# A layer's four latent input steps become one step with six of block 0's expert heads, and the first latent attention carries two instead of four

## The edit

`step_inputs` takes the place of a layer's four calls of `step_input` for the latent blocks. It runs the four blocks one after the other inside one step, with no barrier between them, and carries six expert heads on the 8-slot ring; block n's part of the 256ths is the n-th quarter. The inputs of the next block are loaded and transposed while the block before it ends, into a second `hT` and with rope tables that lie in tiles idle at this time. Its first latent attention carries the other two heads, with the same shares as it had with four. Weights, cached keys and the arithmetic are the same.

```diff
@@ -68,6 +68,7 @@
     4: (7, (14, 36, 44, 52), (20, 24, 24, 24, 20)),
+    2: (7, (14, 36, 44, 52), (20, 24, 24, 24, 20)),
 }
@@ -121,7 +122,7 @@
     def target(self, share):
 
-        return min(len(self.order), len(self.order) * share // 256)
+        return min(len(self.order), int(len(self.order) * share) // 256)
@@ -1160,6 +1161,317 @@
+        zr2 = toep[:, 0:1, 0:6 * HD].rearrange("p h n -> p (h n)")
+        ropeB2 = band[:, 0:6 * HD]
+        toep_flat = toep[:, :, :].rearrange("p h n -> p (h n)")
+        hT2 = toep_flat[:, 512:512 + D].rearrange("p (k n) -> p k n", k=KD)
+        rope_rest = toep_flat[:, 512 + D:512 + D + 2 * ROPE_COLS]
+        rope_tabs = [(t[:, 0:2 * ROPE], t[:, 2 * ROPE:ROPE_COLS])
+                     for t in (rope_t, rope_rest[:, 0:ROPE_COLS], rope_rest[:, ROPE_COLS:2 * ROPE_COLS])]
+        rope_tabs.append((toep_flat[:, 6 * HD:6 * HD + 2 * ROPE], band[:, 6 * HD:8 * HD]))
+        def step_inputs(L, E):
+            hTs = [hT[:, :, :], hT2]
+            c0, c1 = CTX * P, (CTX + 1) * P
+            def of(n):
+                return lambda share: (256 * n + share) / NLAT
+            def slot(n):
+                return slice((n + 1) * P, (n + 2) * P)
+            def act_spilled(n, parts):
+                return 3 * n + parts + (n > 0)
...
+                    for n in range(NLAT):
+                        if n + 1 < NLAT:
+                            sp.wait_ge(xT_done, n + 1)
+                            sp.dma_start(xs[:, :], of_block(x_in[L], n + 2)).then_inc(x_loaded, 16)
+                        sp.wait_ge(spilled, act_spilled(n, 3))
+                        sp.wait_ge(mix_used, n + 1)
+                        sp.dma_start(spill_dram[n + 1, :, 0:SP_C], spill[:, 0:SP_C]).then_inc(stored, 16)
+                        sp.dma_start(spill_dram[n + 1, 0:CH, SP_C:SP_COLS], spill[0:CH, SP_C:SP_COLS]).then_inc(stored, 16)
+                    sp.wait_ge(kv_sb, 16 * (H + 4))
+                    sp.wait_ge(stored, 32 * NLAT)
+                @block.tensor
+                def _(pe):
+                    rows_all = experts_tensor(pe, E)
+                    def transposes(n):
+                        pe.wait_ge(x_loaded, 16 * (n + 1))
+                        for k in range(KD):
+                            last = pe.transpose(ps[:, 4 * 512 + k * P:4 * 512 + (k + 1) * P], xs[:, k * P:(k + 1) * P], ident[:, :])
+                        last.then_inc(xT_done, 1)
+                    transposes(0)
+                    for n in range(NLAT):
+                        share = of(n)
+                        pe.wait_ge(hT_sb, n + 1)
+                        if n:
+                            pe.wait_ge(up_sb, n)
+                        rows_all(share(16))
+                        for i, c in enumerate(IN_ORDER):
+                            width = min(PIECE, IN_COLS - c * PIECE)
+                            if n == 0:
+                                if c in AHEAD:
+                                    pe.wait_ge(w_in_ahead[c], ahead[c])
+                                else:
+                                    pe.wait_ge(piece_in[c], 16)
+                            elif i == 3:
+                                pe.wait_ge(spilled, act_spilled(n, 0))
+                            elif n == 1 and i == 0:
+                                pe.wait_ge(spilled, act_spilled(1, 0))
+                            for k in range(KD):
+                                last = pe.matmul(bank(c, width), hTs[n % 2][:, k, :], w_in[c][:, k, :], start=(k == 0), stop=(k == KD - 1))
+                            last.then_inc(z_done, 1)
+                            rows_all(share(16 + 32 * (i + 1)))
+                            if i == 3:
+                                pe.wait_ge(latent_n, 2 * n + 2)
+                                pe.wait_ge(rope_done, 2 * n + 1)
+                                for k in range(2):
+                                    pe.transpose(bank(5)[:, k * P:(k + 1) * P], cqn[:, k * P:(k + 1) * P], ident[:, :])
+                                pe.transpose(bank(5)[:, 2 * P:3 * P], ckvn, ident[:, :])
+                                pe.transpose(bank(5, parts=CH)[:, 3 * P:4 * P], kr, ident[:, :]).then_inc(latent_T, 1)
+                        if n == 0:
+                            pe.wait_ge(loaded, 16 * 7)
+                        pe.wait_ge(latent_sb, n + 1)
+                        pe.wait_ge(z_act, 2 * n + 1)
+                        pe.wait_ge(z_dve, 2 * n + 2)
+                        for k in range(2):
+                            pe.matmul(bank(2, H * CH), cqT[:, k, :], w_uq[:, k, :], start=(k == 0), stop=(k == 1))
+                        for h in range(H):
+                            pe.matmul(bank(3, parts=NOPE)[:, h * P:(h + 1) * P], w_ukv[:, h, 0:NOPE], ckvT, start=True, stop=True)
+                        pe.matmul(bank(4, GW).rearrange("p (h n) -> p h n", h=H), ckvT, w_ukv[:, :, NOPE:NOPE + VD],
+                                  start=True, stop=True).then_inc(up_done, 1)
+                        pe.wait_ge(rope_done, 2 * n + 2)
+                        for g in range(3):
+                            last = pe.transpose(bank(5)[:, g * P:(g + 1) * P], zr2[:, g * P:(g + 1) * P], ident[:, :])
+                        last.then_inc(qkD_T, 1)
...
+                        if n + 1 < NLAT:
+                            pe.wait_ge(spilled, act_spilled(n, 1))
+                            transposes(n + 1)
+                        rows_all(share(224))
+                        pe.wait_ge(qc_roped, n + 1)
+                        pe.wait_ge(mix_used, n + 1)
+                        for h in range(H):
+                            last = pe.transpose(bank(0, parts=CH)[:, h * P:(h + 1) * P], qc[:, h * CH:(h + 1) * CH], ident[:, :])
+                        last.then_inc(qcT_done, 1)
...
+                    rows_all(256)
+                @block.scalar
+                def _(act):
+                    rows_all = experts_scalar(act, E)
+                    for n in range(NLAT):
+                        share = of(n)
+                        rows_all(share(80))
+                        act.wait_ge(z_done, 5 * n + 2)
+                        if n:
+                            act.wait_ge(rope_done, 2 * n)
+                        act.copy(z[:, 1536:2048], bank(3)).then_inc(z_act, 1)
+                        rows_all(share(144))
...
+                    for n in range(NLAT):
+                        share = of(n)
+                        tab = rope_tabs[n]
+                        rows_all(share(96))
+                        pool.wait_ge(var_done, 2 * n + 1)
+                        pool.tensor_tensor(rstd[:, 1:3], ve[:, 1:3], neg_half[:, 0:2], ALU.pow).then_inc(rstd_done, 1)
+                        pool.wait_ge(z_act, 2 * n + 1)
+                        if n == 0:
+                            pool.wait_ge(loaded2, 32 * NLAT)
+                        else:
+                            pool.wait_ge(latent_T, n)
+                            pool.wait_ge(qkD_T, n)
+                        rope(tab[0], kr[:, NOPE:CH], z[:, C_C + QR + KVR:C_D], 1, CH, ROPE // 2, 0).then_inc(rope_done, 1)
+                        pool.wait_ge(rope_done, 2 * n + 1)
+                        pool.wait_ge(z_dve, 2 * n + 2)
+                        rope(tab[1], zr2, z[:, C_D:C_D + 6 * HD], 6, HD, HD // 2, 0).then_inc(rope_done, 1)
+                        pool.wait_ge(rope_done, 2 * n + 2)
+                        rows_all(share(144))
+                        pool.wait_ge(var_done, 2 * n + 2)
+                        pool.tensor_tensor(rstd[:, 0:1], ve[:, 0:1], neg_half[:, 0:1], ALU.pow).then_inc(rstd_done, 1)
+                        rows_all(share(176))
+                        pool.wait_ge(up_sb, n + 1)
+                        rope(tab[0], qc, qc, H, CH, ROPE // 2, NOPE).then_inc(qc_roped, 1)
+                        pool.wait_ge(qc_roped, n + 1)
+                    finish()
...
+                    def normed(n):
+                        dve.wait_ge(xT_done, n + 1)
+                        for k in range(KD):
+                            last = dve.tensor_scalar(hTs[n % 2][:, k, :], ps[:, 4 * 512 + k * P:4 * 512 + (k + 1) * P],
+                                                     modb[:, L, 1, KD + k:KD + k + 1], modb[:, L, 1, k:k + 1], ALU.mult, ALU.add)
+                        last.then_inc(hT_sb, 1)
+                    normed(0)
+                    for n in range(NLAT):
+                        share = of(n)
+                        rows_all(share(48))
+                        dve.wait_ge(z_done, 5 * n + 1)
+                        dve.tensor_copy(z[:, 1024:1536], bank(2)).then_inc(z_dve, 1)
+                        rows_all(share(96))
+                        dve.wait_ge(z_dve, 2 * n + 1)
+                        dve.wait_ge(z_act, 2 * n + 1)
...
+                        rows_all(share(176))
+                        dve.wait_ge(up_done, n + 1)
+                        if n:
```

(174 more changed lines are left out.)

## The computation

```python
def trunk_layer(x, cond, p, token_mixer):
    sh1, sc1, g1, sh2, sc2, g2 = modulation(cond, p['w_ada'], p['b_ada'])
    outs, state = token_mixer(x * (1 + sc1) + sh1, p)
    x = layer_norm(ALPHA * x + g1 * merge_groups(outs, p['out_norm_g'], p['w_out']), p['ln1_g'], p['ln1_b'])
    x = layer_norm(ALPHA * x + g2 * peer_ffn(x * (1 + sc2) + sh2, p), p['ln2_g'], p['ln2_b'])
    return x, state

def latent_mixer(h, p, ctx, rope):
    hA, hB, hC, hD = split_proj(h, p['w_in'])
    oA = chunk_mlp(hA, p)
    ...
    cq, ckv, krope = split_mla(hC)
    qC = mla_query(cq, p)
    qC = jnp.concatenate([qC[..., :MLA_NOPE], apply_rope(qC[..., MLA_NOPE:], cos_c, sin_c)], -1)
    kC, vC = mla_expand_kv(rms_norm(ckv, p['mla_kv_norm_g']), apply_rope(krope, cos_c, sin_c), p['mla_w_ukv'])
    kX, vX = mla_expand_kv(mla_ckv, mla_krope, p['mla_w_ukv'])
    ...

def peer_ffn(h, p):                                  # one block of 128 tokens
    q = (xb @ p['peer_w_q']).reshape(TOKEN_BLOCK, PEER_HEADS, 2, PEER_HALF)
    s = jnp.einsum('thpd,pnd->thpn', q, p['peer_sub_keys'])
    sv, si = lax.top_k(s, PEER_TOPK)
    ...
    act = jax.nn.gelu(jnp.einsum('thkd,td->thk', p['peer_u'][eid], xb))
    return jnp.einsum('thk,thkd->td', (gate * act), p['peer_v'][eid])
```

## Where the time went without the edit

| | |
|---|---|
| time, median of 3 (lowest to highest) | 4993.93 us (4993.18 to 4995.62) |
| the profiled execution: its time, its span | 4999.57 us, 4997.8 us |
| mean granted TensorE clock | 0.769 of full |
| busy: TensorE, VectorE, GpSimd, ScalarE | 2903.0, 3488.6, 2907.9, 641.9 us |
| moved by DMA | 1676.36 MB, 335 GB/s on average |
| software queue (the gathers), share of 16 engines | 73.0% |

### Its profile

One profiled execution on the slowest core, in us unless ns is written; L12 is line 12 of the kernel. 1 busy time (PEld: TensorE's weight loads), 2 busy tenths in 40 slices (PEclk: granted clock), 3 DMA queues, 4 the chain that ended last, 5 costly groups with the idle time before them and its releaser, 6 DMA issues. The chain is left out here.

```text
span 4997.8 us, 35141 instructions
## 1 busy us (share of the span) xinstructions
PE 2903.0 (58%) x9630; PEld 1540.4 (31%) x9630; DVE 3488.6 (70%) x7204; ACT 641.9 (13%) x1606; POOL 2907.9 (58%) x2913
## 2 busy tenths in 40 slices
PE   5566776456546537555464777646645653664554
PEld 2133344333223313322142334423322341332111
DVE  1145566887977878785678555778796787878765
ACT  0100111021012012100100002112101111210000
POOL 2205665466657657656564665536765765765775
PEclk8787878777768768777687887877876886887667
DMA  6857689699989989987997778869999998998998
GB/s 232 311 227 258 233 318 342 219 417 395 347 356 383 385 317 407 392 336 290 374 385 298 284 258 323 326 242 407 391 332 374 386 367 334 388 407 291 385 391 311
DMA packets 431811, 1676.36 MB, mean 335 GB/s; under 512 B 53232, under 2 KB 61296, under 8 KB 419536
## 3 DMA queue, kind: packets, MB, share of 16 engines
q0 software_dynamic: 374560, 1395.49, 73.0%
q1 hardware_dynamic: 57056, 278.63, 14.2%
HBM read 1652.84 MB, written 27.36 MB: 336 GB/s over the span
## 5 line engine op out<-in xcount | busy, mean ns | idle before, releaser
L585 PE MATMUL ps<-ring,diag 128*128 128x512 f32 x1440 | 846.9, 731 | 737.7 <-ACT diag L559 652.9
L515 POOL DMA_INDIRECT ring<-in_peer_v,eid_s x720 | 730.4, 1014 | 510.6 <-PE ps L585 261.8
L515 POOL DMA_INDIRECT ring<-in_peer_u,eid_s x720 | 800.2, 1111 | 296.5 <-issue 157.1
L617 DVE CUSTOM_DVE_ANT_0 ring<-ring,ps 128x1024 f32<-128x1024 f32 x560 | 674.9, 1217 | 272.3 <-DMA ring<-in_peer_u,eid_s 268.1
L585 PE MATMUL ps<-W,diag 128*128 128x512 f32 x1120 | 616.0, 685 | 301.9 <-DMA W<-in_peer_v,eid_s 201.7
L617 DVE CUSTOM_DVE_ANT_0 W<-W,ps 128x1024 f32<-128x1024 f32 x560 | 671.1, 1216 | 117.4 <-DMA W<-in_peer_u,eid_s 113.5
L515 POOL DMA_INDIRECT W<-in_peer_u,eid_s x560 | 599.1, 1070 | 212.7 <-issue 123.1
L515 POOL DMA_INDIRECT W<-in_peer_v,eid_s x560 | 563.5, 1006 | 258.9 <-issue 134.6
L585 PEld LDWEIGHTS ps<-ring,diag 128*128 128x128 f32 x1440 | 312.7, 231 | 1159.3 <-issue 975.5
L627 DVE SCALAR_TENSOR_TENSOR acc<-ring,wsel,acc 128x1024 f32<-128x1024 f32 x360 | 470.2, 1306 | 87.3 <-DMA ring<-in_peer_v,eid_s 57.3
L585 PEld LDWEIGHTS ps<-W,diag 128*128 128x128 f32 x1120 | 222.1, 213 | 600.4 <-issue 322.5
(11 more groups left out here) (238 smaller groups left out, 3372.4 us busy)
## 6 DMA issues: line engine op xcount, KB each, us to landing
W<-in_w_q SPq DMA_DIRECT2D x40, 2048.0 KB
W<-in_w_ada POOLq DMA_DIRECT2D x20, 2048.0 KB, 8.6
W<-in_w_out SPq DMA_DIRECT2D x10, 4096.0 KB, 29.6
W<-in_w_in SPq DMA_DIRECT2D x16, 2048.0 KB, 11.2
ring<-in_peer_u,eid_s POOLq DMA_INDIRECT x720, 8.4
ring<-in_peer_v,eid_s POOLq DMA_INDIRECT x720, 6.4
toep<-mod_rows SPq DMA_DIRECT2D x20, 512.0 KB, 8.8
aux<-mod_rows SPq DMA_DIRECT2D x18, 512.0 KB, 12.3
```

The source lines that it names most:

```text
L515: pool.indirect_dma_start(slot(E, r), None, a["peer_u"] if kind == "u" else a["peer_v"], bass.IndirectOffsetOnAxis(ap=eid_s[:, h % 4, k:k ...
L585: last = pe.matmul(acc_ps[:, c * 512:(c + 1) * 512], diag[:, (E.by_pe[r] - 1) % DIAGS, :], slot(E, r)[:, c * 512:(c + 1) * 512], start=Fal ...
L617: dve.tensor_tensor_reduce(out=slot(E, r), in0=slot(E, r), in1=x2, scale=1.0, scalar=0.0, op0=ALU.mult, op1=ALU.add, accum_out=dots[:, h % ...
```

## On the chip

New time over old: 1.019, so slower.

The changed kernel takes 5096.95 us (median of 3, 5086.49 to 5101.71) against 4993.93 us before: 1.019 times as long, 95% interval 1.0166 to 1.0213. The forecast was 4970 us. The profiled execution spans 5084.7 us, 86.9 us more than before; the stretch from the start of the latent inputs to the end of the first latent attention grew by 43 us in layer 0 and 46 us in layer 1, so nearly all of it lies where the change acts.

What follows compares the result with a forecast made beforehand. The merged input step was taken as bound by transfers, the attention by its own chain. Per layer +35 - 48 = -13 us, over two layers -26 us, about 4968 us; forecast 4970 us, between 4925 and 5018.

Steps and rivals of the forecast that it cites:

- The input step's transfers: Merged input step, six heads: 223 us of transfers before plus 88 us for two added heads, 311 us.
- The idle time of the transfer queue in the merged step: Merged input step: 25 us idle, against about 78 us in the old steps, so about 336 us, 35 more.
- the context input step: Nearest case taken for the merged step: two heads on the same eight slots, 130 us at share 0.85, 20 us idle.
- That idle time can be filled by more rows: Input steps: two more heads' 88 us of transfers mostly fill about 78 us of idle queue, making the step transfer-bound.
- The attention gives back 24 us a head: First latent attention, four heads to two: bound by its own chain, it returns 24 us a head, 48 us.
- The strongest way to the other side: Attention returns only 15 us a head, gathers stall behind GpSimd, merged step 350 us: 5032 us; slower had chance 0.25.

## Looking back

### Why the prediction was wrong

The forecast was 4970 us, faster; the kernel takes 5096.95 us, 1.019 times the 4993.93 us before, 127 us over the forecast. The main cause is the move of two expert heads, not the merge. With the merge alone, four heads in the merged step, the kernel took 4971.69 us, 0.9942 times the 5000.10 us of the kernel before beside it. With the move alone, separate steps with 2, 2, 1 and 1 heads, it took 5105.41 us, 1.0211 times. In the merged step two more heads cost 106 us a layer (281 to 387 us); the attention that lost them gave back 40 to 43 us (286 us before, 289 us with the merge alone, 246 us now); the merge gave 20 us.

- **The input step's transfers: right.** 311 us were forecast for six heads, and 0.80 of 387 us = 310 us were measured.
- **The idle time of the transfer queue in the merged step: wrong, and the step that failed.** The prediction took 25 us, so that the step would be bound by its transfers, and leaned on the context input step, which is idle for 20 us with two heads. But that step holds one block and the merged step four: it measured 77 us, 19 us a block. The separate steps of before were idle for 17 to 22 us each, 78 us together; the merge with four heads left 59 us, so the barriers were worth about 20 us, and the rest is inside the blocks. So the step took 387 us instead of 336: 51 us a layer, 102 us of the 127.
- **That idle time can be filled by more rows: wrong, and the idea behind it.** A second head in a separate step cost 48 and 50 us, more than its 44 us of transfers, though a step with one head left the queue idle for 17 to 22 us. The idle time isn't room that waits for work: it comes when GpSimd, which issues every gather in program order, is at its own work or waits for a slot, and more rows do not change that. In each block GpSimd spends 9 to 10 us on an inverse root and two rotations; what is outstanding by then lands within 5 us, and a stretch of 8 us follows with shares of 0.06, 0.01, 0.02 and 0.00 in the four blocks, 31 us of the 77. The trace of the kernel before has the same stretches, 28 us of its 78. With the rotations on VectorE and the same heads they are gone and the step fell to 367 us, but the idle time only to 55 us, since GpSimd's waits for a free slot rose from 57 to 79 us. With twelve slots instead of eight the step fell to 359 us (about 5 us of that, by estimate, a load left out) and the idle time to 61 us; the waits for a slot fell to 23 us, but three of the four empty stretches stayed, and VectorE's waits for GpSimd's inverse roots rose from 48 to 64 us. With TensorE taking rows also inside its 7 us groups the step fell to 378 us. So GpSimd's own instructions and the short ring each hold a part, TensorE's grouping a small one, and the first two reliefs each came with more of another wait. Whether the three together would remove it all was not tried. By themselves eight slots are no limit: experts alone took 362 us on eight (one execution), 359 us on sixteen.
- **The attention gives back 24 us a head: right in mechanism, a little too large.** It gave 20 to 22 us a head (40 to 43 us for two), from 34 us between eight and four heads, as the step nears its own chain; the DMA share there fell from 0.80 to 0.59. VectorE's longest waits in that step are for TensorE and ScalarE at the step's own work, and one wait of 11 us is for gathers:

```profile
DVE aux L1806 <- PE ps L1608: 20.8, 11, 5.3
DVE big L1858 <- ACT toep L1715: 19.1, 2, 15.7
DVE aux L1843 <- PE ps L1621: 16.3, 1, 16.3
...
DVE ring L618 <- DMA ring<-in_peer_u,eid_s: 11.0, 1, 11.0
```

- **The strongest way to the other side: the right place, far too small.** It had the gathers stall behind GpSimd and the merged step at 350 us, with 15 us a head back from the attention and 5032 us in all; the gathers did stall there, but the step took 387 us and the attention gave more.

The Trainium skill, GPSIMD Engine Reference, section Key points, says that indirect DMAs can be issued by GpSimd alone and that elementwise work is structurally about 2 times faster on VectorE. The traces agree: every gather in them is GpSimd's, and the largest product of a rotation (128x384) took 1.00 us on GpSimd in the merged step's first block and 0.558 us on VectorE, 1.8 times. In the other three blocks it took 2.06 us on GpSimd; the last section shows what ran beside it.

### What to carry to other kernels

Before work is moved into a step because its transfer queue is idle, look in windows of a few us at what the engine that issues the transfers does in the gaps; where it is at other work or waits for a slot, more transfers make the step longer: here a moved head cost 48 to 53 us, for 44 us of transfers. Idle time that lies at barriers is worth a merge (here about 20 us a layer), and it should be told apart from idle time inside by the windows of one step, not taken from the step's mean share. Count idle time by what repeats, here by block. Take the price of one more unit from a step that already carries it: here the context input step with two heads (130 us, against 82 us with one in the first latent step) already pointed to about 48 us a head, nothing hidden, though the two steps hold different blocks. More buffers shorten the waits for a buffer (57 to 23 us with twelve slots instead of eight), but not the gaps in which the issuing engine does other work: three of four stayed.

### What was not expected of the hardware

VectorE and GpSimd made each other's instructions longer while GpSimd rotated. VectorE's dot products, all of one form, in its timeline in the changed kernel (start, duration); the first ran beside the small rotation of the key, the second beside the large one:

```profile
2932.86 1.21 DVE L618 CUSTOM_DVE_ANT_0 ring<-ring,x2e 128x1024 f32<-128x1024 f32 x1
...
2935.39 2.02 DVE L618 CUSTOM_DVE_ANT_0 ring<-ring,x2e 128x1024 f32<-128x1024 f32 x1
```

2.0 us instead of 1.2 us. Of the 96 dot products in the merged step 14 took 1.47 us or more, each of them beside one of GpSimd's rotation instructions; with the rotations on VectorE none of the 96 took over 1.32 us. The Trainium skill, GPSIMD Engine Reference, section Key points, says that GpSimd shares its SBUF interfaces with VectorE, with contention where a VectorE instruction has two SBUF inputs; this instruction reads the ring and x2e, both in SBUF, and the trace agrees.

GpSimd's side is longer too. The 128x384 sum that ends the large rotation took 1.86 us in all four blocks of the changed kernel; in the kernel with the merge alone it took 0.99 us in a block where VectorE had no instruction at that time. In the changed kernel's first block the 128x384 product took 1.00 us, and VectorE's weighted sum beside it 2.12 us instead of 1.28 us. First the sum of the kernel with the merge alone, then this product:

```profile
2858.67 0.99 POOL L1369 TENSOR_TENSOR toep<-band,aux 128x384 f32<-128x384 f32 x1
...
2844.36 1.00 POOL L1364 TENSOR_TENSOR band<-big,aux 128x384 f32<-128x384 f32 x1
```

So a part of the time for which GpSimd's rotations keep the queue empty comes from VectorE's rows beside them. What it costs the step as a whole was not measured by itself.
